# Sums of squares ahead of a projection: VectorE's last addition as a rounded part and a rest, and two one-pass products in place of one fp32 product

## What was changed

In seven of the eight sums (all but the first half of the first norm of layer 0) VectorE's fold is three operations, each of which waits for the one before: the sum rounded to fp32r (`hi_room`, in the space of an eviction buffer), the first tile less that, and that difference plus the second tile, also in fp32r (`sum_lo`, in the space of `acc`). TensorE sums both parts over the partitions with two fp32r products into the same bank. The sums of the norms behind a projection (`post_sum`) stay as they were.

```diff
+def fold_order(layer, norm, half):
+    return 2 * norm + half + min(layer, 1)
+
+def split_sum(layer, norm, half):
+    return (layer, norm, half) != (0, 0, 0)
...
         acc = sb("acc", [P, 2, T])
+        sum_lo = sb("sum_lo", [P, T], F32R, place["acc"])
         E = [sb(f"evac{i}", [P, 2, T]) for i in range(2)]
+        sum_hi = [sb(f"sum_hi{i}", [P, T], F32R, place[f"evac{i}"]) for i in range(2)]
...
+        pre_hi, pre_left = signal("pre_hi", 3), signal("pre_left", 3)
...
+        def hi_room(half):
+            return sum_hi[0][:, cols(half)] if half else sum_hi[1][:, cols(1)]
...
             def sum_squares(layer, squares, n, sums, bank, half):
                 pe.wait_ge(squares.sem, squares.at(layer, n))
-                pe.matmul(ps[:, bank, 0:H2], ones[:], acc[:, 0, cols(half)], start=True, stop=True)\
+                if sums is post_sum or not split_sum(layer, (n - 4) // 8, half):
+                    pe.matmul(ps[:, bank, 0:H2], ones[:], acc[:, 0, cols(half)], start=True, stop=True)\
+                      .then_inc(sums.sem, 1)
+                    return
+                pe.matmul(ps[:, bank, 0:H2], ones[:].bitcast(F32R), hi_room(half), start=True, stop=False)
+                pe.matmul(ps[:, bank, 0:H2], ones[:].bitcast(F32R), sum_lo[:, cols(half)], start=False, stop=True)\
                   .then_inc(sums.sem, 1)
...
+                def split_fold(ly, half, added, n, hi_made, left, order):
+                    room = hi_room(half)
+                    vec.wait_ge(added.sem, added.at(ly, n))
+                    vec.tensor_tensor(room, acc[:, 0, cols(half)], acc[:, 1, cols(half)], ALU.add)\
+                       .then_inc(hi_made.sem, 1)
+                    vec.wait_ge(hi_made.sem, hi_made.at(ly, order))
+                    vec.tensor_tensor(acc[:, 0, cols(half)], acc[:, 0, cols(half)], room, ALU.subtract)\
+                       .then_inc(left.sem, 1)
+                    vec.wait_ge(left.sem, left.at(ly, order))
+                    vec.tensor_tensor(sum_lo[:, cols(half)], acc[:, 0, cols(half)], acc[:, 1, cols(half)], ALU.add)\
+                       .then_inc(added.sem, 1)
...
                 def add_squares(ly, norm, half):
...
-                    fold(ly, half, pre_acc, 8 * norm + 4 * half + 3)
+                    fold(ly, half, pre_acc, 8 * norm + 4 * half + 3) if not split_sum(ly, norm, half) else \
+                        split_fold(ly, half, pre_acc, 8 * norm + 4 * half + 3, pre_hi, pre_left, fold_order(ly, norm, half))
```

## What the kernel has to compute

```python
def rmsnorm(x, g):
    xf = x.astype(jnp.float32)
    y = xf * lax.rsqrt(jnp.mean(xf * xf, -1, keepdims=True) + EPS)
    return (y * g.astype(jnp.float32)).astype(x.dtype)

def layer(x, ...):
    h = rmsnorm(x, g_pre_mix)
    p = jnp.einsum('bld,dc->blc', h, w_in)
    ...
    x = x + rmsnorm(m, g_post_mix)
    h = rmsnorm(x, g_pre_ffn)
    f = jax.nn.silu(h @ w_gate) * (h @ w_up)
    x = x + rmsnorm(f @ w_down, g_post_ffn)
```

## Baseline

| | |
|---|---|
| time, median of 3 runs | 1272.62 us (1272.54 to 1273.02) |
| time of the profiled execution | 1272.25 us |
| its span | 1270.4 us |
| TensorE (PE) busy | 1258.3 us, 99% |
| VectorE (DVE) busy | 889.3 us, 70% |
| ScalarE (ACT) busy | 542.6 us, 43% |
| chain that ended last | PE 97%, DVE 2%, issue 1% |
| PE's waits for the scaled eviction L1595 | 0.8 us in 4 waits, the longest 0.2 us |

### Profiler output for the unedited kernel

One profiled execution on the slowest core, in us unless ns is written; L12 is line 12 of the kernel. 1 busy time (PEld: TensorE's weight loads), 2 busy tenths in 40 slices (PEclk: granted clock), 3 DMA queues, 4 the chain that ended last, 5 costly groups with the idle time before them and its releaser, 6 DMA issues.

```text
span 1270.4 us, 24809 instructions
## 1 busy us (share of the span) xinstructions
PE 1258.3 (99%) x10305; PEld 1235.9 (97%) x10305; DVE 889.3 (70%) x1277; ACT 542.6 (43%) x853; POOL 37.5 (3%) x64
## 2 busy tenths in 40 slices
PE   9999999999999999999999999999999999999997
PEld 8999998999999999999999999999999999999996
DVE  6746687599888888422696557967898888871225
ACT  6432224557445455322453412364644444462222
POOL 3000002000000000000030000010000000000000
PEclk9999999999999999999999999999999999999998
DMA  9122225213333333221542221252223333232221
GB/s 310 55 67 84 68 62 160 69 49 100 91 101 101 101 101 100 67 92 54 164 137 84 84 69 54 70 183 67 67 67 101 100 100 101 84 109 75 78 89 71
DMA packets 144566, 120.16 MB, mean 95 GB/s; under 512 B 5624, under 2 KB 141064, under 8 KB 144200
## 3 DMA queue, kind: packets, MB, share of 16 engines
q1 hardware_dynamic: 141408, 108.97, 28.4%
q0 software_dynamic: 2752, 9.05, 2.4%
q10 hardware_dynamic: 296, 0.56, 0.1%
HBM read 113.87 MB, written 4.69 MB: 93 GB/s over the span
## 4 chain that ended last, share of the span: by engine, by line
PE 97%; DVE 2%; issue 1%; ACT 0%; POOL 0%; DVEq 0%; ACTq 0%; POOLq 0%
PE ps L670 22%; PE ps L672 21%; PE ps L671 21%; PE ps L1075 9%; PE ps L1076 9%; PE ps L1077 9%; PE ps L837 1%; PE ps L880 1%; PE ps L864 1%; PE ps L702 1%; DVE r_pre L1589 1%; PE ps L924 1%; PE ps L799 1%; PE ps L859 0%; PE ps L755 0%
## 5 line engine op out<-in xcount | busy, mean ns | idle before, releaser
L1512 DVE TENSOR_TENSOR w_lo<-w_raw,w_hi 128x1024 fp32r<-128x1024 f32 (+1 forms) x144 | 165.0, 1161 | 173.9 <-ACT w_hi L1144 173.6
L1075 PE MATMUL ps<-t_hi,g_whi 128*128 128x272 f32 x896 | 258.3, 288 | 0.8 <-ACT g_whi L1374 0.8
L1076 PE MATMUL ps<-t_hi,g_wlo 128*128 128x272 f32 x896 | 258.6, 289 | 0.0
L1077 PE MATMUL ps<-t_lo,g_whi 128*128 128x272 f32 x896 | 258.2, 288 | 0.0
L670 PE MATMUL ps<-h_hi,w_hi 128*128 128x272 f32 x832 | 248.1, 298 | 0.6 <-DVE evac L1595 0.4
L672 PE MATMUL ps<-h_lo,w_hi 128*128 128x272 f32 x832 | 240.3, 289 | 0.0
L671 PE MATMUL ps<-h_hi,w_lo 128*128 128x272 f32 x832 | 240.1, 289 | 0.0
L1144 ACT ACTIVATE w_hi<-w_raw 128x1024 fp32r<-128x1024 f32 (+1 forms) x144 | 142.8, 1007 | 157.2 <-DMA w_raw<-in_w_down 120.8
L670 PE MATMUL ps<-f_hi,w_hi 128*128 128x272 f32 x704 | 202.8, 288 | 0.0
L672 PE MATMUL ps<-f_lo,w_hi 128*128 128x272 f32 x704 | 202.5, 288 | 0.0
L671 PE MATMUL ps<-f_hi,w_lo 128*128 128x272 f32 x704 | 202.4, 287 | 0.0
(11 more groups left out here) (209 smaller groups left out, 2064.0 us busy)
## 6 DMA issues: line engine op xcount, KB each, us to landing
w_raw<-in_w_in SPq DMA_DIRECT2D x52, 512.0 KB, 3.8
w_raw<-in_w_down SPq DMA_DIRECT2D x36, 512.0 KB, 3.4
g_blk<-in_w_gate SPq DMA_DIRECT2D x64, 256.0 KB, 3.1
g_blk<-in_w_up SPq DMA_DIRECT2D x64, 256.0 KB, 3.3
w_raw<-in_w_out SPq DMA_DIRECT2D x16, 512.0 KB, 3.5
w_raw<-in_w_gate SPq DMA_DIRECT2D x12, 512.0 KB, 4.0
w_raw<-in_w_up SPq DMA_DIRECT2D x12, 512.0 KB, 3.8
w_raw<-in_w_down SPq DMA_DIRECT2D x16, 256.0 KB, 2.7
```

Of the source, the lines that this page charges most:

```text
L1075: pe.matmul(out, wh, t_hi[i][:, k, :], start=begins and k == 0, stop=False, skip_group_check=True)
L1076: pe.matmul(out, wl, t_hi[i][:, k, :], start=False, stop=False, skip_group_check=True)
L1077: mm = pe.matmul(out, wh, t_lo[i][:, k, :], start=False, stop=(k == 3), skip_group_check=True)
L1512: vec.tensor_tensor(w_lo[s][:, 0:nk, :], w_raw[s][:, 0:nk, :], w_hi[s][:, 0:nk, :], ALU.subtract)\
```

## Forecast, written ahead of the run

TensorE was taken to bound the kernel nearly everywhere (99% busy). The terms 1.05 + 1.39 + 0.27 - 0.21 gave +2.5 us, so 1275.1 us was predicted, range 1272.8 to 1276.3.

## On the chip

The kernel needs nearly the same time, 0.21% more.

The kernel with the change takes 1274.72 us (median of 16 runs, 1273.77 to 1275.7); in the same comparison the kernel before takes 1272.36 us (16 runs, 1270.17 to 1273.22). The ratio is 1.0021, with a 95% interval of 1.0014 to 1.0028: slower by about 2.4 us, on the border of 0.2% as forecast.

A forecast was written before the change was run, and what follows sets the result against it.

The forecast's parts named there:

- The saving of TensorE: In each of 7 sums, two one-pass products cost 0.25 us against 0.46 us: 0.21 us less each, 1.5 us in all.
- The delay of VectorE: The fold becomes three dependent operations 0.47 us apart: VectorE 0.94 us later per sum, 1.88 us after both halves of a norm.
- the late second reciprocal: Reciprocals start 1.05, 1.39 and 0.17 us later in three norms; TensorE resumes that much later, whatever it saved ahead.
- the FFN norm of layer 0: VectorE has only 0.75 us to spare before the second half's reciprocal, so TensorE resumes 1.05 us later.
- the mixer norm of layer 0: First norm of layer 0: VectorE idles 5 us there, so 0.21 us is saved.
- The first mis-sized term: FFN norm of layer 1: VectorE has 0.41 us to spare before the reciprocal, so TensorE resumes 1.39 us later.
- has next to no other idle time there, so the delay arrives whole: From 252 us on, VectorE's idle time before the reciprocals is nearly all it has, so nothing else absorbs the delay.
- The second mis-sized term: Mixer norm of layer 1: 0.27 us lost, with the reciprocal 0.17 us late and late low parts adding about 0.1 us.
- late low parts: In the mixer norm of layer 1, late low parts of h add about 0.1 us.

## Afterwards

### Why the prediction was right, and which of its terms were mis-sized

**The main cause.** The kernel is slower because the two added operations per sum stand in VectorE's in-order queue ahead of work that TensorE needs soon, and TensorE bounds the kernel. With only these operations added and the fp32 product kept, the kernel took 1274.85 us (ratio to before 1.0018, interval 1.0009 to 1.0026), as much as the whole change with 1274.72 us. With only the cheaper products, it took 1269.82 us (0.9981, 0.9972 to 0.9990). These are medians; the kernel before took 1272.34 us beside them and 1272.36 us beside the whole change.

**The saving of TensorE.** The prediction put it at 0.21 us per sum: 0.46 us for the fp32 product, 0.25 us for two one-pass products. With the cheaper products and none of the added operations, TensorE's starts moved forward by 0.20 to 0.22 us at each of seven sums, 1.47 us in all. The Trainium skill, "FP8 and Floating Point Precision", section "TensorE Precision Notes", counts four passes through the array for true fp32; the 0.46 us of this trace against 0.125 us for one pass agree with that: it is 3.7 times as much.

**The delay of VectorE.** It was put at 0.94 us per sum, from an operation of 0.44 us and a step of 0.47 us to a dependent one. Measured were steps of 0.47 and 0.48 us. The Trainium skill, "VectorE: DVE Perf Modes", section "The TRN2 errata — SBUF-src ops pay a fixed extra latency per instruction", gives (N + 151) / 0.96 ns for an fp32 addition of two tensors; as an estimate for 272 columns that is 441 ns, and the trace has 441 to 445 ns. So about a third of each added operation is its fixed part, and halves of 272 columns pay it twice.

**What reached TensorE.** The prediction held that the late second reciprocal sets when TensorE resumes, whatever was saved ahead of it. Losses are told here by how much later TensorE's products start behind a norm than in the kernel before, less how much later they start ahead of it. In the FFN norm of layer 0 it forecast 1.05 us of loss, and the trace has 1.06 us; in the mixer norm of layer 0, where VectorE idles for 5 us, it forecast a gain of 0.21 us, and the trace has 0.20 us. That the savings are swallowed was right too: with the fp32 product kept, the four norms lost 2.87 us, with the whole change 2.66 us, so of the 1.47 us saved only 0.21 us got through, all of it in the mixer norm of layer 0.

**The first mis-sized term: the FFN norm of layer 1.** Forecast 1.39 us, measured 1.06 us. The prediction took only the 0.41 us in front of the second reciprocal off VectorE's delay. The step that failed is that VectorE "has next to no other idle time there, so the delay arrives whole". In layer 1 the kernel before has one more idle time in front of the last addition of squares, and the kernel after has none:

```profile
893.97 1.55 DVE L1583 TENSOR_TENSOR acc<-acc,evac 128x544 f32<-128x544 f32 x2
895.98 0.73 DVE L1583 TENSOR_TENSOR acc<-acc,evac 128x544 f32<-128x544 f32 x1 [0.46 <-DVE acc L1583]
```

```profile
896.07 2.38 DVE L1618 TENSOR_TENSOR acc<-acc,evac 128x544 f32<-128x544 f32 x3
```

The three additions take 2.74 us from the first start to the last end before, and 2.38 us after, so 0.36 us less. With that the delay left for the reciprocal is 1.88 - 0.08 - 0.41 - 0.36 = 1.03 us, near the 1.06 us measured, and 0.41 and 0.36 us make 0.77 us, about as much as the 0.75 us in layer 0. But it isn't slack that VectorE's delay used up. With the change in the second halves alone, VectorE starts these additions 0.30 us later than before and TensorE enters the norm 0.30 us later than before, so nothing in this norm has delayed VectorE yet, and the idle time is missing all the same:

```profile
894.27 2.38 DVE L1618 TENSOR_TENSOR acc<-acc,evac 128x544 f32<-128x544 f32 x3
```

With the cheaper products alone, the 0.46 us are there, as in the kernel before. What opens this idle time isn't shown: the row names only VectorE's own addition. With the change in the second halves alone both FFN norms lost the same 0.11 us. The other idle time of this stretch, 0.59 us in front of the last low parts of x times the gain, is 0.59 us in both kernels and in both FFN norms, so it took up nothing.

**The second mis-sized term: the mixer norm of layer 1.** Forecast 0.27 us, of which 0.1 us for late low parts, measured 0.74 us. The step that failed here is that the late reciprocal sets when TensorE resumes. The reciprocal still had 0.28 us of idle time in front of it, and TensorE didn't wait for the eviction behind it. What was underrated are the low parts of x times the gain, which VectorE makes behind the first half's sum. The products in front of which TensorE waits in the kernel after:

```profile
651.09 0.28 PE L724 MATMUL ps<-sum_lo,ones 128*128 128x272 f32 x1
651.45 0.36 PE L687 MATMUL ps<-h_hi,w_hi 128*128 128x272 f32 x1
...
652.90 0.29 PE L689 MATMUL ps<-h_lo,w_hi 128*128 128x272 f32 x1
653.59 0.37 PE L687 MATMUL ps<-h_hi,w_hi 128*128 128x272 f32 x1 [0.41 <-DVE h_lo L1588]
```

The first starts 0.36 us after the one before it and the second 0.69 us, where the pace is 0.125 us; with the slow restarts that is 0.96 us, less 0.21 us for the cheaper sum. Behind the second sum a wait for the next weights' low part is new, and it takes the place of the wait for the scaled eviction that the kernel before has, so that it adds nothing; first before the change, then after:

```profile
663.86 0.39 PE L670 MATMUL ps<-h_hi,w_hi 128*128 128x272 f32 x1 [0.20 <-DVE evac L1595]
```

```profile
662.02 0.37 PE L687 MATMUL ps<-h_hi,w_hi 128*128 128x272 f32 x1 [0.42 <-DVE w_lo L1534]
```

With the change in the first halves alone this norm lost the same 0.74 us and the kernel took 1274.04 us (1.0015, 1.0006 to 1.0024), while with the second halves alone it gained 0.21 us here and the kernel took 1272.08 us (0.9996, 0.9987 to 1.0005). In the FFN norms these waits occur as well, 0.6 us each, but the late reciprocal would have stopped TensorE anyway.

**Two errors that cancel.** One term was 0.33 us too large and the other 0.47 us too small, so the forecast sum of +2.5 us met 2.66 us by the traces of the norms and 2.4 us by the medians. That the sum came out so near is luck: of the three places of loss one had the wrong cause, and in another an idle time was overlooked that the kernel after no longer has.

### What to carry to other kernels

A saving on the bounding engine is worth only what the next wait behind it leaves; list that wait for each place before adding up the savings. An operation added to an in-order queue delays everything behind it that has a deadline, so compare the delay with the slack of each (here low parts, next weights, reciprocal), in every layer and with all idle times in between, and not only with that of the last. An idle time whose cause isn't known is no slack to count on: here one of 0.46 us was gone in a kernel that had not yet delayed the engine there. An added operation is nearly free where the queue idles soon after it: behind the last low parts of an FFN norm, one delay of 0.94 us cost 0.11 us, and with a second one ahead of it the norm lost 1.06 us.

### What the runs showed of the hardware that was not expected

In the middle of its trace the kernel before has 3.4 us at a granted clock of 0.50, so 1.2 GHz in place of 2.4 GHz. The windows of the kernel before, and then the same window of the kernel after (busy time of PE, PEld, DVE, ACT, POOL, then the granted clock, the DMA share and GB/s):

```profile
187.00:191.00 4.00, 4.00 (x92) 3.72 (x91) 3.97 (x7) 0.00 (x0) 0.00 (x0) 1.00 0.39 126
191.10:194.50 3.40, 3.40 (x13) 2.71 (x12) 2.65 (x4) 2.05 (x8) 1.56 (x3) 0.50 0.03 7
```

```profile
191.10:194.50 3.40, 3.40 (x25) 2.90 (x24) 3.19 (x5) 2.05 (x8) 1.00 (x2) 1.00 0.14 49
```

By the profile TensorE was busy all the time in the 4 us ahead of it, with 92 products. But 80 of these are small, of 32 and of 8 columns, and fill 2.6 us:

```profile
187.98 0.65 PE L901 MATMUL ps<-probs_s,v_tok 32*64 32x32 f32 x16
188.56 2.04 PE L908 MATMUL ps<-qds,st_s 128*64 128x8 f32 x64
```

It did 13 products in the slow stretch where the kernel after did 25, and the offset between the two fell by 1.6 us. Four of the six traces of this study have such a stretch in mid-run, three at 190.4 to 191.1 us and that of the second halves alone at 809.4 us, all behind these small products. The trace of the change and that of the products alone have the small products and no such stretch. What decides it isn't shown.

The medians carry this too. Of the 33 runs of the kernel before, the three with a mean granted clock of 0.993 took 1273.64 to 1274.08 us, and the one with 0.999 took 1269.56 us. The runs of the kernels weren't alike in this: the average is 0.9957 for the 33 runs before and 0.9971 both for the change and for the products alone. Among the runs at 0.997 the kernel before has a median of 1272.07 us (7 runs), the change 1274.92 us (7 runs) and the products alone 1269.89 us (4 runs). So at an equal clock the change costs some 2.9 us and the products alone save some 2.2 us, on few runs. Whether the code has a part in the clock isn't shown. At this size, medians are to be compared at an equal clock, and a cause is read from the offsets within its own stretch.
